# One decoder step on one core: 16 projection units as seven products of quarters each

## The diff under test

Only the 12 units of xbc and the 4 of z2 are computed in another way. A unit's weights are cut into quarters (two halves of the 16 blocks, two chunks of columns), the right side into quarters as well (two halves of the blocks, two halves of 144 of the 288 columns), and the two chunks are put together from seven products of quarters. A product is 8 matmuls of 128x128 weights by 144 columns. GpSimd forms four sums of the weights per unit (three into the fourth ring slot, one in place) and, once, four sums of the right side, which take the place of `xT`; ScalarE copies three partial results out of PSUM (`hold`), and VectorE adds them up in PSUM (`join`). So `xT` is stored to memory early in glu and loaded back ahead of the scan, and the ring has three slots in co, xbc and z2. The loops over co, xbc and so are written out, and some semaphores are merged.

```diff
+SHORT = ("co", "xbc", "z2")
+SEVEN = [("xbc", n) for n in range(12)] + [("z2", n) for n in range(4)]
+ORDER = {unit: f for f, unit in enumerate(SEVEN)}
+HK, HT = KC // 2, T // 2
...
+def ring_plan():
+    plan, held, at = {}, {}, 0
+    for name, units in PHASES:
+        if name == "gs" or name not in SHORT:
+            at = 0
+        for u in range(len(units)):
+            s = at % (RING - 1 if name in SHORT else RING)
+            plan[name, u] = (s, len(held.setdefault(s, [])), held[s][-1] if held[s] else None)
+            held[s].append((name, u))
+            at += 1
...
+        spare = ring[:, RING - 1].rearrange("p k n -> p (k n)")
+        wsum = [spare[:, P * HK * j:P * HK * (j + 1)].rearrange("p (k n) -> p k n", k=HK) for j in range(3)]
+        held_p = [spare[:, 3 * P * HK + 3 * HT * j:3 * P * HK + 3 * HT * (j + 1)] for j in range(2)]
...
+            stream("glu", last=RING)
+            sp.dma_start(x_keep, xflat).then_inc(S["x_kept"], 16)
+            stream("glu", first=RING)
...
+                if u == RING - 1:
+                    sp.wait_ge(S["joined"], ORDER["z2", 3] + 1)
+                unit("gs", u)
+            sp.wait_ge(S["x_kept"], 16)
+            sp.dma_start(xflat, x_keep).then_inc(S["x_kept"], 16)
...
+            def weight_sums(name, n):
...
+                gp.wait_ge(slot_loaded[s], 16 * (r + 1))
+                if f:
+                    gp.wait_ge(S["wsum_used"], 2 * f - 1)
+                gp.tensor_tensor(s1, a21, a22, ALU.add).then_inc(S["wsum_ready"], 1)
+                if f:
+                    gp.wait_ge(S["wsum_used"], 2 * f)
+                gp.wait_ge(S["wsum_ready"], 4 * f + 1)
+                gp.tensor_tensor(s2, s1, a11, ALU.subtract).then_inc(S["wsum_ready"], 1)
+                if f:
+                    last, m = SEVEN[f - 1]
+                    b, k = banks_of(m)[0]
+                    gp.wait_ge(bank_ready[b], use(last, b, k))
+                gp.wait_ge(S["wsum_ready"], 4 * f + 2)
+                gp.tensor_tensor(s4, a12, s2, ALU.subtract).then_inc(S["wsum_ready"], 1)
+                gp.tensor_tensor(a21, a11, a21, ALU.subtract).then_inc(S["wsum_ready"], 1)
...
+            def hold(name, n, between=None):
...
+                ac.wait_ge(S["wsum_used"], 2 * f + 1)
+                ac.activation(held_p[f % 2][:, 0:T], bank[a_][:, 0:T], ACT.Copy).then_inc(S["held"], 1)
+                if between:
+                    between()
+                ac.wait_ge(S["wsum_used"], 2 * f + 2)
+                ac.activation(held_p[f % 2][:, T:T + HT], bank[b_][:, HT:T], ACT.Copy).then_inc(S["held"], 1)
...
+            def seven(name, n, s, rhs):
...
+                fill(name, a_, ka)
+                product(bank[a_], 0, quarter(0, 0), part(0, 0), first=True)
+                pe.wait_ge(S["rsum_ready"], 1)
+                pe.wait_ge(S["wsum_ready"], 4 * f + 1)
+                product(bank[a_], 1, summed(0), right_sum(0)).then_inc(S["wsum_used"], 1)
+                fill(name, b_, kb)
+                product(bank[b_], 0, quarter(1, 1), right_sum(3), first=True)
+                pe.wait_ge(S["wsum_ready"], 4 * f + 2)
+                product(bank[b_], 1, summed(1), right_sum(1)).then_inc(S["wsum_used"], 1)
+                pe.wait_ge(S["held"], 2 * f + 1)
+                product(bank[a_], 0, quarter(1, 0), part(1, 0))
+                pe.wait_ge(S["wsum_ready"], 4 * f + 3)
+                product(bank[a_], 1, summed(2), part(1, 1), last=True).then_inc(bank_ready[a_], 1)
+                pe.wait_ge(S["held"], 2 * f + 2)
+                pe.wait_ge(S["wsum_ready"], 4 * f + 4)
+                product(bank[b_], 1, quarter(0, 1), right_sum(2), last=True).then_inc(bank_ready[b_], 1)
...
+            def join(name, n):
...
+                ve.wait_ge(S["held"], 2 * f + 2)
+                dve.link(ve, ve.tensor_tensor(p6, p6, p1, ALU.add))
+                take(name, a_, ka)
+                dve.mark(ve.tensor_tensor(bank[a_][:, hi], bank[a_][:, hi], p6, ALU.add))
+                take(name, b_, kb)
+                dve.link(ve, ve.tensor_tensor(p1, bank[b_][:, hi], p1, ALU.add))
+                dve.mark(ve.tensor_tensor(bank[b_][:, lo], bank[b_][:, lo], p1, ALU.add))
+                dve.link(ve, ve.tensor_tensor(bank[b_][:, hi], p1, p5, ALU.add))
+                ve.sem_inc(S["joined"], 1)
```

More of the change, by code:

```diff
@@ L9 @@
-from contextlib import ExitStack, contextmanager, nullcontext
+from contextlib import ExitStack, contextmanager
 import concourse.bass as bass
@@ L47 @@
 GS0, GC0 = GLU0 + 2 * D, GLU0 + 3 * D
-GLU_N, XBC_N = 4, 3
+GLU_N = 4
 CO_UNITS = "aaaapppppppp"
@@ L66, in phase_uses @@
 def phase_uses(name):
-    steps, units = {n: (s, u) for n, s, u in PHASES}[name]
-    return {**{b: steps * units.count("p") // 2 for b in range(4)}, **{b: steps * units.count("c") for b in (6, 7)}}
+    units = UNITS[name]
+    return {**{b: units.count("p") // 2 for b in range(4)}, **{b: units.count("c") for b in (6, 7)}}
+def ring_plan():
[8 more added lines that the diff above has]
+            at += 1
+        if name == "gs":
+            at = 0
+    return plan, {s: len(h) for s, h in held.items()}, {s: h[-1] for s, h in held.items()}
+PLAN, HELD, LAST = ring_plan()
 class Count:
@@ L253, in hybrid_step @@
         xstrip = carve(t, 512); t += 512
+        xflat, hflat = [x.rearrange("p k n -> p (k n)") for x in (xT[:], hT[:])]
+        in_x = [[(0, halves(xflat, HK * HT * j))] for j in range(4)]
+        RHS = {"xbc": in_x, "z2": in_x}
         fold_rows = xg
@@ L403, in hybrid_step @@
                  "so": (w_so, 0), "wo": (w_o, 0)}
[L404 to L408, removed]
+        ada0, au = {}, 0
+        for name, units in PHASES:
+            ada0[name] = au
+            au += units.count("a")
         assert au == 6 * SEG
-        MOE_R = rnd
         SLOT_OF = [(4, 5, 0), (1, 2, 3)]
@@ L445, in hybrid_step, with nth_of, banks_of, released @@
         BIG_ID = 1024
[L447 to L456, removed]
+        def nth_of(units, u):
+            return units[:u].count(units[u])
+        def banks_of(n):
+            return [(c % 4, c // 4) for c in (2 * n, 2 * n + 1)]
+        def released(eng, name, u):
+            units = UNITS[name]
+            n = nth_of(units, u)
+            if units[u] == "a":
+                eng.wait_ge(S["ada_used"], ada0[name] + n + 1)
+            elif units[u] == "c":
+                eng.wait_ge(bank_ready[7], use(name, 7, n))
+            elif name == "gs":
+                eng.wait_ge(bank_ready[4], use("ssd", 4, 2 * n + 1))
+            else:
+                b, k = banks_of(n)[1]
+                eng.wait_ge(bank_ready[b], use(name, b, k))
         def seg_banks(seg):
             return (4 + seg % 2, 6 + seg % 2) if seg < 2 else (4, 5)
-        def steps_of(eng, steps):
-            return eng.Fori(0, steps) if steps > 1 else nullcontext(0)
         block = ctx.enter_context(nc.Block())
@@ L470, in _, with unit @@
         def _(sp):
-            def unit(name, units, i, u):
-                n, _, _, _ = place(units, u)
+            def unit(name, u):
+                units, (s, _, before) = UNITS[name], PLAN[name, u]
+                n = nth_of(units, u)
+                if before:
+                    released(sp, *before)
                 if units[u] == "a":
                     seg, k = (ada0[name] + n) // SEG, (ada0[name] + n) % SEG * AROWS
-                    sp.dma_start(ada_slot(u % RING), w_ada[:, k:k + AROWS, seg * ACOLS:(seg + 1) * ACOLS]).then_inc(
-                        slot_loaded[u % RING], 16)
+                    sp.dma_start(ada_slot(s), w_ada[:, k:k + AROWS, seg * ACOLS:(seg + 1) * ACOLS]).then_inc(
+                        slot_loaded[s], 16)
@@ L485, in unit @@
[L485 to L519, removed]
@@ L521, in _, with stream @@
+                    src = w[:, :, c0 + n * UC:c0 + (n + 1) * UC]
+                sp.dma_start(ring[:, s], src).then_inc(slot_loaded[s], 16)
+            def stream(name, first=0, last=None, between=None):
+                for u in range(first, len(UNITS[name]) if last is None else last):
+                    if between:
+                        between(u)
+                    unit(name, u)
             sp.dma_start(crow[0:1], a["c_prompt"]).then_inc(S["c_loaded"], 16)
@@ L524, in _ @@
             sp.dma_start(xrow[0:NS, 2], a["x_sample"].rearrange("b l n -> (b l) n")).then_inc(S["x_loaded"], 16)
-            stream("ada", rest=False)
-            for u in range(RING, 16):
+            for u in range(16):
                 if u == 12:
@@ L530, in _ @@
                     sp.dma_start(cstrow[0:CST - P, 1], cst[P:CST]).then_inc(S["cst_loaded"], 16)
[L531 to L534, removed]
+                unit("ada", u)
+            stream("glu", last=RING)
+            sp.dma_start(x_keep, xflat).then_inc(S["x_kept"], 16)
+            stream("glu", first=RING)
+            stream("z1", last=RING)
             sp.wait_ge(S["tail_rows"], 4)
@@ L585, in _ @@
                 sp.sem_inc(S["sf_free"], 1)
```

(177 more changed lines are left out.)

224 lines of the change are left out of this document (81 added, 143 removed).

## The program it belongs to

```
mod = silu(c) @ w_ada + b_ada                       # 6 x 2048 columns
h = rmsnorm(x) * (1 + sc1) + sh1
z, xbc, dt, glu, gate_ssd, gate_conf = split(h @ w_in)   # 2048 | 3072 | 32 | 4096 | 2048 | 2048 columns
xbc = silu(causal_dwconv(xbc, width 4))             # 3072 columns, then the chunked scan
y = rmsnorm_groups((ssd(xbc, dt) + d * xs) * silu(z)) @ w_ssd_out
v = silu(layernorm(causal_dwconv(glu_a * sigmoid(glu_g), width 31))) @ w_conf_out
x = x + g1 * ((sigmoid(gate_ssd) * y + sigmoid(gate_conf) * v) @ w_o)
x = x + g2 * moe(rmsnorm(x) * (1 + sc2) + sh2)      # 32 experts, two of one group per token
return rmsnorm(x)                                   # and the new states
```

## Baseline

| what | value |
|---|---|
| median of 3 runs | 2104.06 us (2097.65 to 2116.82) |
| span of the profiled execution | 2100.8 us |
| TensorE busy | 1912.3 us, 91% |
| VectorE busy | 739.8 us, 35% |
| ScalarE busy | 243.7 us, 12% |
| GpSimd busy | 272.6 us, 13% |
| chain that ended last | TensorE 76%, DMA 19%, VectorE 2% |

### Its profile

How to read it: one execution, slowest core, us unless ns; L and a number is a source line. 1 busy time by engine, 2 the same in 40 slices (tenths; PEclk the granted TensorE clock), 3 DMA queues, 4 the chain that set the end, 5 groups by cost and what they waited for, 6 DMA issues and landing times.

```text
span 2100.8 us, 32538 instructions
## 1 busy us (share of the span) xinstructions
PE 1912.3 (91%) x12849; PEld 1396.9 (66%) x12849; DVE 739.8 (35%) x1622; ACT 243.7 (12%) x591; POOL 272.6 (13%) x454
## 2 busy tenths in 40 slices
PE   7599999999989999999999999999989987777774
PEld 3177777776757777777776757776777765555552
DVE  3135756656120132331655641110033232222224
ACT  1010000002140000002222220011120100000002
POOL 1013341506000000000111110010001111111111
PEclk9799999999999999999999999999989999999997
DMA  9965754553684433426544475659539999999984
GB/s 380 394 232 181 279 191 162 168 188 137 245 280 140 146 121 120 150 90 186 150 122 148 148 236 176 221 215 366 190 125 422 423 422 423 423 420 409 403 354 176
DMA packets 243667, 512.57 MB, mean 244 GB/s; under 512 B 18048, under 2 KB 208700, under 8 KB 213684
## 3 DMA queue, kind: packets, MB, share of 16 engines
q1 hardware_dynamic: 232765, 494.75, 64.3%
q0 software_dynamic: 10784, 16.21, 2.2%
HBM read 498.70 MB, written 37.15 MB: 255 GB/s over the span
## 4 chain that ended last, share of the span: by engine, by line
PE 76%; DMA 19%; DVE 2%; ACT 1%; issue 1%; POOL 0%; DVEq 0%; SPq 0%; POOLq 0%; ACTq 0%
PE bank L1324 45%; DMA ring<-in_w_exp_down 13%; PE bank L1559 6%; PE bank L1332 6%; PE bank L1843 4%; PE bank L1866 3%; PE bank L1343 3%; DMA ring<-in_w_ada 3%; PE bank L1545 1%; PE bank L1574 1%; PE bank L1591 1%; PE bank L1392 1%; PE bank L1828 1%; PE bank L1552 1%; DMA ring<-in_w_conf_out 1%
## 5 line engine op out<-in xcount | busy, mean ns | idle before, releaser
L1324 PE MATMUL bank<-hT,ring 128*128 128x288 f32 x2304 | 566.1, 408 | 3.1 <-DVE hT L2038 3.1
L1324 PEld LDWEIGHTS bank<-hT,ring 128*128 128x128 f32 x2304 | 439.4, 191 | 132.0 <-issue 11.0
L1324 PE MATMUL bank<-work,ring 128*128 128x288 f32 x1536 | 379.3, 409 | 5.6 <-DMA ring<-in_w_conf_out 4.1
L1324 PEld LDWEIGHTS bank<-work,ring 128*128 128x128 f32 x1536 | 292.7, 191 | 93.8 <-issue 5.2
L1866 PE MATMUL bank<-ring,work 128*64 128x512 f32 x512 | 116.9, 598 | 31.6 <-DMA ring<-in_w_exp_down 28.6
L1843 PE MATMUL bank<-ring,work 128*64 128x128 f32 x2048 | 120.3, 276 | 27.1 <-DMA ring<-in_w_exp_gate 14.1
L1843 PE MATMUL bank<-work 128*64 128x128 f32 x2048 | 120.2, 277 | 25.1 <-DMA work<-in_w_exp_up 12.7
L1843 PEld LDWEIGHTS bank<-ring,work 128*64 128x64 f32 x2048 | 114.0, 138 | 40.1 <-issue 25.3
L1843 PEld LDWEIGHTS bank<-work 128*64 128x64 f32 x2048 | 114.4, 139 | 37.6 <-issue 21.2
L2099 DVE SCALAR_TENSOR_TENSOR rs<-work,vcol,rs 128x256 f32<-128x256 f32 x232 | 133.4, 575 | 0.0
L1559 PE MATMUL bank<-hT,ring 128*128 128x288 f32 x512 | 130.0, 413 | 0.0
(11 more groups left out here) (428 smaller groups left out, 1415.6 us busy)
## 6 DMA issues: line engine op xcount, KB each, us to landing
ring<-in_w_in SPq DMA_DIRECT2D x52, 2048.0 KB, 8.2
ring<-in_w_ada SPq DMA_DIRECT2D x48, 2048.0 KB, 11.9
ring<-in_w_exp_down SPq DMA_DIRECT2D x32, 2048.0 KB, 28.2
work<-in_w_exp_gate SPq DMA_DIRECT2D x16, 2048.0 KB, 27.7
work<-in_w_exp_up SPq DMA_DIRECT2D x16, 2048.0 KB, 28.1
ring<-in_w_exp_gate SPq DMA_DIRECT2D x16, 2048.0 KB, 27.7
ring<-in_w_exp_up SPq DMA_DIRECT2D x16, 2048.0 KB, 28.2
ring<-in_w_conf_out SPq DMA_DIRECT2D x8, 2048.0 KB, 9.9
```

The lines of the kernel that those rows point to most:

```text
L1324: mm = nc.tensor.matmul(bank[b][:, 0:T], ring[:, s, kk, j * P:(j + 1) * P], rhs[:, kk], start=(kk == 0), stop=(kk == KC - 1))
```

## A guess before measuring

The prediction took TensorE as the limit where the change acts: 26 us saved by the products, less 8 for the ring and about 3 for the last join, net 15 us, giving 2090 us, range 2074 to 2112.

## Measured

The edit saved 0.53% of the run time.

| what | before | changed |
|---|---|---|
| median of 15 runs | 2106.46 us (2097.65 to 2116.82) | 2096.45 us (2087.97 to 2100.72) |
| ratio | 1 | 0.9947, 95% interval 0.9933 to 0.9962 |
| span of the profiled execution | 2100.8 us | 2098.9 us |
| VectorE busy | 739.8 us, 35% | 870.8 us, 41% |
| GpSimd busy | 272.6 us, 13% | 435.9 us, 21% |

The kernel is 0.5% faster, 8 to 14 us by the interval. The two profiled executions are only 1.9 us apart: that of before took some 4 us less than its median, that of the changed kernel some 4 us more. So the whole is judged by the runs, and the traces are read by stretches.

What follows compares the result with a forecast made beforehand.

Steps and rivals of the forecast that it cites:

- The rate of the products: In xbc and z2: 124 ns per record of 144 columns, 13.9 us per unit, 26 us saved over 16 units.
- The rival that weight loads of 190 ns follow one after another: TensorE's products: 21.4 us per unit, 94 us more, about 2209 us; chance of slower by over 1%: 0.13.
- GpSimd's sums: Four weight sums per unit: 7.6 us, perhaps 11 beside VectorE's taps and joins, fitting within 13.9 us of products.
- the joins have the same room: VectorE's additions of partial results lie beside TensorE's path and fit within the 13.9 us of a unit.
- The ring: Between z1 and co: three slots delay co's first loads; first p unit moves from 599.3 to about 607, 8 us lost.
- the moves of x: Saving x to memory and reloading it should hide beside other work; no cost was set down.
- The last join: The last addition of partial results before the scan costs about 3 us more.
- the sum, 26 - 11 = 15 us: Whole kernel: 26 us won by the products less 11 us lost to ring and last join, net 15 us.

## Review

### Why the forecast of 2090 us held in direction and range, and where it missed

The outcome has one cause and two leaks. The seven products save 1.80 us per unit, 28.8 us over 16 units (15.52 to 13.72 us each, in the phases xbc and z2); 10 us are lost ahead of co, the phase before xbc, because its loads are issued late from a ring cut to three slots, and 10 us in z2 because GpSimd's sums slow VectorE and TensorE then waits for a late join. Measured: ratio 0.9947, 11 us (8 to 14). With both leaks closed the kernel took 2079.8 us where the changed kernel on the same chip took 2099.0.

The rate of the products. The forecast took 124 ns per record of 144 columns, from 115 ns at 128 columns in the router, 13.9 us per unit and 26 us in all. Measured: 13.72 us per unit, 122.5 ns, 28.8 us. The rival that weight loads of 190 ns follow one after another, 21.4 us per unit, did not come: loads overlap.

GpSimd's sums. For the four sums of a unit the forecast had 7.6 us alone and perhaps 11 beside VectorE, against 13.9 us of products. Four sums of 2.4 us came to 9.6 us, and with their length cut to an eighth a unit still took 13.72 us. They set no product back, as said.

The step that failed is "the joins have the same room", that is, that VectorE's additions of the partial results fit beside the products without harm. VectorE's room was reckoned from its own short operations, and the slowing was put on GpSimd's side alone. In the trace it is VectorE that waits: an operation of 0.3 us lasts 2.3 to 2.5 when a sum runs, and in xbc VectorE went from 31% busy to 97%. It still kept pace with the products. But the taps of the samples behind the last chunk took 21.3 us instead of 9.1, the first join of z2 came behind them, and TensorE stood for 7.0 us. The turning of the rows around that stop took 8.0 us longer than before, and the product behind it, at half clock, 1.9 us more. Two runs show both halves of this: with the sums cut to an eighth, joins kept, VectorE was at 48% and the stall gone (xbc and z2 226.0 us instead of 235.9); with the full sums and the first join merely placed ahead of the sample taps, the stall was gone too (226.8 us).

The ring. The forecast was 8 us lost between the phases z1 and co (a units hold rows of `w_ada`, p units weights of a projection), since with three slots co's first loads would be issued only after the last p unit of z1, and five loads would then follow. The loss measured was 9.95 us, 29.68 us instead of 19.73. The time of issue came as forecast: the first three loads left at 581.25 us, where the kernel before sent two at 559.03 and 560.90. The fourth waited until 591.29 and the fifth, the first p load, until 597.31 for slots to come free, so the five took 29.6 us to the first p unit where about 27 were set down. That three slots are the whole reason isn't shown: the first load went to the slot of the last p unit of z1, and held back two loads whose slots were free. Allowing co's first four loads all four slots, started at slot 0, brought 19.76 us. The kernel with three slots and the moves of x, but plain products, has the same loss (29.73 us) and 254.4 us for xbc and z2 as before: the loss is the ring's at that one place, and no wait for the moves of x shows, as forecast.

The last join. About 3 us were set down; TensorE waits 1.89 us ahead of the scan against 1.25 before, so 0.6 us.

That the sum, 26 - 11 = 15 us, came out near the 11 us measured is partly luck: a gain taken too small (28.8) stood against a loss taken too small, as the 9.9 us in z2 were missing from it. The ledger 28.8 - 9.95 - 1.0 - 9.9 - 0.65 gives 7.3 us at the start of the scan. Its 1.0 is lost at the head of co, where the first 64 records took 18.3 us instead of 17.3; the granted clock was 0.50 in their first 3.8 us, against 0.67 in the first 3.7 us before. The traces at the start of the scan are 5.7 us apart, and the changed kernel's was 1.6 us behind already at the last a unit of z1, so 7.3 as well. The runs show 11; no trace shows where the rest comes from, and single executions of the kernel before lie up to 19 us apart. From the scan to the router the traces lie between 547.3 and 551.1 us in all kernels but the one with plain products (543.5), with no wait that the edits move; this spread stays open.

### What to carry to other kernels

When work moves to an idle engine, reckon not only whether it finishes in time, but what its instructions do to the neighbours' instructions while they run, and follow the slowed neighbour to the end of the stage, where its queue order decides who waits. A wait that an overloaded engine causes can often be taken away by moving the one operation that others need ahead of the long ones. A buffer taken from a ring can be paid for where the loads are tightest, here at the change from one phase to the next, and not in the phase that uses the buffer. When the number of slots changes, look at which slot the first load behind the change goes to: in a queue that works in order, one load for a busy slot holds back those for free ones.

### What the runs showed of the hardware

GpSimd's sums, both inputs and the output in SBUF, held up VectorE's operations on SBUF alone and those with two SBUF inputs: a tensor_scalar of 256 elements took 2.25 us instead of 0.35, an addition of two SBUF operands into PSUM 1.58 instead of 0.31, and both ended about when the sum did. An addition with one operand in PSUM ran through beside a sum in 0.32 us, and so did short copies out of PSUM (0.15 and 0.18). The sums themselves took 2.4 us, where GpSimd's multiplications of 1024 elements took 1.9 in the scan of the kernel before; what makes the difference wasn't tested. The Trainium skill, "SBUF — State Buffer", section "SBUF: two separate sides", calls the pair of ports that the two engines share "an **exclusive lock**, not a bandwidth split", held for the whole instruction; by that rule VectorE waits out a sum as these rows show, and the trace agrees.

TensorE gave 122.5 ns per record of 144 columns with a full 128x128 float32 weight load each, and 242.5 ns per record of 288 columns: at either length 2.5 ns more than twice the columns at 2.4 GHz (120 and 240 ns), although each load lasts 190 ns. The Trainium skill, "TensorE: Matmul & The Clock Gate", section "Back-to-back issue gap", has 81 ns for a sustained matmul of 128 columns with its load; an estimate that counts a record, which takes twice its columns, as two such would be 162 ns and 18.1 us for a unit. The trace differs, and its 13.72 us decide.

The granted clock was 0.52 from 947 to 951 us, behind the 7.0 us in which TensorE stood and 1.7 us of small matmuls. It was also 0.55 at the start of xbc (742.4 to 746.2), where TensorE had not stood but had run 4.2 us of small matmuls; the kernel before shows 0.57 at that place, so this is no cost of the change.
